# Last block of an eight-core mixer kernel: order of normalisations, loads and stores, and the final tile's scaling

## The diff under test

In the conv phase of the last block, the two tiles left over from block 2 are now normalised in groups 0 and 1 (as in the blocks before); they were normalised in conv group 2 and in gate group 0. SyncE issues the three residual loads of the last block before the stores of those two tiles. The copies of the last two conv rows (`ncp`) go from VectorE to ScalarE, after the conv groups. For the last tile VectorE multiplies by g into `og` (the memory of `xc[0]`), while ScalarE squares; ScalarE then multiplies `og` by the root. The normalisation of the tile before it comes behind these on VectorE.

```diff
--- before.py
+++ after.py
@@ -316,6 +316,8 @@
 
     st_end = stat[:, 180:184]
 
+    og = xc[0]
+
     def x_rows(b, i):
         return x_s[0:64, :] if is_smp(b, i) else x_p[(T0[b] + i) * 128:(T0[b] + i + 1) * 128, :]
 
@@ -329,10 +331,10 @@
 
     sems(*[f"full{i}" for i in range(8)], "scale")
 
-    sems("siluc", "sq", "ht_act", "aH1", "raw0", "h1", "mod_act", "t1", "c1", "sgA", "vn", "vz", "sgG", "csq")
+    sems("siluc", "sq", "ht_act", "aH1", "raw0", "h1", "mod_act", "t1", "c1", "sgA", "vn", "vz", "sgG", "csq", "ncp", "e3")
 
     sems("xn", "ht_dve", "bsp", "bsT", "lgx", "ssH", "bg", "ada", "aH0", "raw1", "sh", "shb", "h0", "beta", "mod_dve", "halo", "s", "tap1", "tap0", "bc", "vst", "vag",
-         "vrs", "vnm", "tU", "mb", "bias2", "smp", "gate", "cg", "cr", "c2", "c3", "ncs", "ncp", "eg", "er", "e2", "e3")
+         "vrs", "vnm", "tU", "mb", "bias2", "smp", "gate", "cg", "cr", "c2", "c3", "ncs", "eg", "er", "e2", "og")
 
     sems("consts", "ident", "sel", "xe", "xp", "spH", "ones", "wt", "wblk", "yA", "vp", "vS1", "vS2", "yG", "cp", "ep")
 
@@ -788,6 +790,11 @@
                         scale_v(b, i)
                     if b == SB:
                         scale_v_sample()
+            if last:
+                act.wait_ge(S["s"], ca(b, 3))
+                for jj in range(4):
+                    ins = act.copy(out=ncp_sb[:, jj, :], in_=spad[jj][:, NP[b]:NP[b] + 2])
+                ins.then_inc(S["ncp"], 1)
             for j in range(4):
                 if 1 < b < NB - 1:
                     if j == 0:
@@ -819,6 +826,11 @@
         square_c(NB - 1, 0)
         square_half(0)
         square_half(1)
+        act.wait_ge(S["ep"], 1)
+        for n in range(2):
+            sl = slice(512 * n, 512 * n + 512)
+            act.wait_ge(S["og"], n + 1)
+            act.activation(out=og[:, sl], in_=og[:, sl], func=AF.Copy, scale=st_end[:, 3:4]).then_inc(S["e3"], 1)
 
 
     def vector_program(dve):
@@ -1123,18 +1135,14 @@
                 conv_s(b, j)
                 conv_tap(b, j, 1)
                 conv_tap(b, j, 0)
-                if b == 2 or b == 3:
-                    if j == 0:
-                        out_norm(b - 2, 2)
-                        out_mean(b - 2, 3)
-                    if j == 1:
-                        out_norm(b - 2, 3)
+                if j == 0:
+                    out_norm(b - 2, 2)
+                    out_mean(b - 2, 3)
+                if j == 1:
+                    out_norm(b - 2, 3)
                 if b == SB and j == 0:
                     dve.wait_ge(S["ssH"], 4)
                 conv_b(b, j)
-                if last and j == 2:
-                    out_norm(b - 2, 2)
-                    out_mean(b - 2, 3)
                 if 1 < b < NB - 1 and j + 1 < NTS[b + 1]:
                     scale_x(b + 1, j + 1)
                 if j == (1 if last else 2):
@@ -1179,12 +1187,7 @@
                         out_mean(b - 1, j - 1)
                     if j < NTS[b - 1]:
                         out_gate(b - 1, j)
-                    if j == 0:
-                        for jj in range(4):
-                            ins = dve.tensor_copy(out=ncp_sb[:, jj, :], in_=spad[jj][:, NP[b]:NP[b] + 2])
-                        ins.then_inc(S["ncp"], 1)
-                        out_norm(b - 2, 3)
-                    else:
+                    if j > 0:
                         out_norm(b - 1, j - 1)
                 elif b > 0:
                     out_gate(b - 1, j)
@@ -1196,15 +1199,16 @@
         end_half(0)
         out_mean(NB - 1, 0)
         end_half(1)
-        out_norm(NB - 1, 0)
+
+        for n in range(2):
+            sl = slice(512 * n, 512 * n + 512)
+            dve.wait_ge(S["er"], n + 1)
+            dve.tensor_tensor(out=og[:, sl], in0=ob[TILE[(NB - 1, 1)] % 3][:, sl], in1=gf_bc[:, sl],
+                              op=ALU.mult).then_inc(S["og"], 1)
         dve.wait_ge(S["csq"], TILE[(NB - 1, 1)] + 2)
         dve.scalar_tensor_tensor(out=st_end[:, 2:3], in0=st_end[:, 0:1], scalar=EPS, in1=st_end[:, 1:2], op0=ALU.add,
                                  op1=ALU.add).then_inc(S["e2"], 1)
-        dve.wait_ge(S["ep"], 1)
-        for n in range(2):
-            o = ob[TILE[(NB - 1, 1)] % 3][:, 512 * n:512 * n + 512]
-            dve.scalar_tensor_tensor(out=o, in0=o, scalar=st_end[:, 3:4], in1=gf_bc[:, 512 * n:512 * n + 512],
-                                     op0=ALU.mult, op1=ALU.mult).then_inc(S["e3"], 1)
+        out_norm(NB - 1, 0)
 
 
     def gpsimd_program(pool):
@@ -1346,14 +1350,11 @@
                 pool.affine_select(out=Wblk[:], in_=Wblk[:], compare_op=ALU.is_ge, fill=0.0, base=0,
                                    pattern=[[0, 8], [-4, 16], [0, 4]], channel_multiplier=1).then_inc(S["wblk"], 1)
             for j in range(4 if b > 1 else 0):
-                if b == 2 or b == 3:
-                    if j + 1 < NTS[b + 1]:
-                        root_x(b + 1, j + 1)
-                    if j == 0:
-                        root_c(b - 2, 3)
+                if b < NB - 1 and j + 1 < NTS[b + 1]:
+                    root_x(b + 1, j + 1)
+                if j == 0:
+                    root_c(b - 2, 3)
                 y_a(b, j)
-                if last and j == 2:
-                    root_c(b - 2, 3)
                 if j == (1 if last else 2):
                     root_v(b, b if b <= SB else b + 1)
                     if b == SB:
@@ -1451,11 +1452,12 @@
                 store_y(b - 2, 3)
                 if 2 < NTS[b + 1]:
                     transpose_x(b + 1, 2)
-            if last:
-                store_y(b - 2, 2)
             if b > 1:
                 for i in range(3):
                     load_residual(b - 1, i)
+            if last:
+                store_y(b - 2, 2)
+                store_y(b - 2, 3)
             if b == SB:
                 sp.wait_ge(S["vS2"], 1)
                 sp.dma_start(out=nvs[:, :], in_=vnS[:, :]).then_inc(S["o_nvs"], 16)
@@ -1466,7 +1468,6 @@
             if last:
                 sp.wait_ge(S["ncp"], 1)
                 sp.dma_start(out=ncpT[:, :], in_=ncp_sb[:].rearrange("p j r -> p (j r)")).then_inc(S["o_ncp"], 16)
-                store_y(b - 2, 3)
                 for i in range(3):
                     store_y(b - 1, i)
                 continue
@@ -1485,7 +1486,7 @@
             sl = slice(512 * n, 512 * n + 512)
             sp.wait_ge(S["e3"], n + 1)
             sp.dma_start(out=y_p[(T0[4] + 1) * 128:(T0[4] + 2) * 128, sl],
-                         in_=ob[TILE[(4, 1)] % 3][:, sl]).then_inc(S[f"o_e{n}"], 16)
+                         in_=og[:, sl]).then_inc(S[f"o_e{n}"], 16)
 
         for t in range(3):
             sp.wait_ge(S[f"o_y{t}"], 16 * len([n for n in range(len(TILE) - 1) if n % 3 == t]))
```

## The computation

```python
def mixer_layer(x, c, conv_buf, w_ada, b_ada, g_norm, w_in, conv_w, g_v, b_v, w_s, b_s, w_out):
    mod = jax.nn.silu(c) @ w_ada + b_ada
    shift, scale, gate = jnp.split(mod[:, None, :], 3, axis=-1)
    h = rms_norm(x, g_norm) * (1 + scale) + shift          # (B, T, 1024)
    p = h @ w_in                                            # (B, T, 3584)
    h_a, b_a, c_a, z_a, u_b, v_b, z_b = split(p)            # 512 columns each
    s = c_a * h_a
    s_pad = jnp.concatenate([conv_buf, s], axis=1)
    conv = sum(conv_w[k] * s_pad[:, k:k + t] for k in range(3))
    y_a = b_a * conv * jax.nn.silu(z_a)
    new_buf = s_pad[:, t:]                                  # last two rows: an output
    v_n = layer_norm(v_b, g_v, b_v)
    y_b = u_b * chunk_spatial_mix(v_n, w_s, b_s) * jax.nn.silu(z_b)   # 128-row chunks
    y = jnp.concatenate([y_a, y_b], axis=-1) @ w_out
    return x + gate * y, new_buf, v_n
# y_prompt, y_sample = rms_norm(result, g_final)
```

## Baseline

| | |
|---|---|
| median of 3 runs | 329.01 us (328.71 to 329.27) |
| profiled execution, its own time | 329.27 us |
| span of the profiled execution, slowest core (7) | 327.7 us |
| spans of the eight cores | 324.3 to 327.7 us |
| busy: PE, DVE, ACT, POOL | 291.6, 210.3, 122.2, 119.8 us |
| 277 to 288 us (conv groups 0 and 1 of the last block, V): PE, DVE busy of 11.00 | 11.00, 6.10 us |
| 288 to 301 us: PE, DVE busy of 13.00 | 12.80, 8.45 us |
| 301 to 314 us (gate phase of the last block): PE, DVE busy of 13.00 | 11.85, 11.39 us |
| 314 to 328 us (tail): PE, DVE busy of 14.00 | 3.66, 9.17 us |
| stores of a tile (512 KB): issue to landing, median | 2.7 us |

### One profiled run, no edit

One profiled execution on the slowest core, in us unless ns is written; L12 is line 12 of the kernel. 1 busy time (PEld: TensorE's weight loads), 2 busy tenths in 40 slices (PEclk: granted clock), 3 DMA queues, 4 the chain that ended last, 5 costly groups with the idle time before them and its releaser, 6 DMA issues.

```text
span 327.7 us, 5983 instructions; the slowest of 8 cores (324.3 to 327.7 us)
## 1 busy us (share of the span) xinstructions
PE 291.6 (89%) x1795; PEld 150.4 (46%) x1795; DVE 210.3 (64%) x404; ACT 122.2 (37%) x219; POOL 119.8 (37%) x175
## 2 busy tenths in 40 slices
PE   0267999999796999999999999999999999999960
PEld 0144445544342444444455454446555557776520
DVE  3283545568994654528978748668864666657984
ACT  3362444474324223305453145634116342242221
POOL 7873490063651352902325334222432112221311
PEclk9999999999998999999999999999999999999996
DMA  6999999999999970899145634213390102618333
GB/s 169 322 185 167 171 168 165 156 172 157 199 215 170 176 152 14 140 227 282 76 102 156 158 132 145 75 64 95 100 231 26 32 2 89 168 51 208 100 128 128
DMA packets 24435, 46.50 MB, mean 142 GB/s; under 512 B 11090, under 2 KB 11474, under 8 KB 23892
## 3 DMA queue, kind: packets, MB, share of 16 engines
q0 software_dynamic: 8064, 21.24, 36.1%
q1 hardware_dynamic: 16340, 24.89, 27.7%
HBM read 50.76 MB, written 8.85 MB: 182 GB/s over the span
## 4 chain that ended last, share of the span: by engine, by line
PE 51%; DVE 15%; DMA 15%; issue 9%; POOL 4%; ACT 2%; DVEq 1%; SPq 1%; POOLq 0%; ACTq 0%
PE pb L456 26%; DMA wada<-wsc_l 8%; PE pb L465 6%; PE pb L471 6%; PE pb L506 5%; DVE tmp L935 5%; PE pb L507 5%; DMA xc<-x_p 5%; DVE ob L1035 2%; PE pb L542 1%; POOL xa L1213 1%; DVE st L961 1%; DMA xa<-x_s 1%; PE pb L490 1%; DVE ob L1013 1%
## 5 line engine op out<-in xcount | busy, mean ns | idle before, releaser
L456 PE MATMUL pb<-hT,win_bf 128*128 128x512 bf16 (+3 forms) x720 | 131.0, 340 | 0.0
L456 PEld LDWEIGHTS pb<-hT,win_bf 128*128 128x128 bf16 x720 | 70.2, 98 | 57.1 <-issue 2.9
L506 PE MATMUL pb<-wout_bf,yT 128*128 128x512 bf16 (+1 forms) x128 | 48.7, 380 | 2.0 <-POOL yT L1263 1.2
L507 PE MATMUL pb<-wout_bf,yT 128*128 128x512 bf16 (+1 forms) x128 | 48.5, 379 | 0.0
L1257 POOL TENSOR_TENSOR yT<-tmp,tmp 128x512 bf16<-128x512 f32 (+3 forms) x20 | 23.8, 1191 | 56.5 <-DVE tmp L948 46.4
L1263 POOL TENSOR_TENSOR yT<-tmp,tmp 128x512 bf16<-128x512 f32 (+3 forms) x20 | 22.3, 1116 | 50.8 <-DVE tmp L988 31.7
L935 DVE SCALAR_TENSOR_TENSOR tmp<-spad,pv,tmp 128x512 f32<-128x512 f32 (+2 forms) x40 | 29.4, 736 | 16.2 <-ACT tmp L689 9.6
L471 PE MATMUL pb<-wv_bf,hT 128*128 128x512 bf16 (+1 forms) x136 | 30.5, 380 | 2.1 <-DVE tmp L948 2.1
L739 ACT ACTIVATE junk<-ob 128x1024 bf16<-128x1024 f32 (+1 forms) x16 | 16.9, 1053 | 38.8 <-DVE ob L1021 38.8
L710 ACT ACTIVATE tmp<-pb 128x512 f32<-128x512 f32 (+3 forms) x20 | 10.4, 519 | 52.1 <-PE pb L456 51.6
L689 ACT ACTIVATE tmp<-spad,pv 128x512 f32<-128x512 f32 (+2 forms) x20 | 12.7, 636 | 37.5 <-DVE spad L914 20.0
(11 more groups left out here) (126 smaller groups left out, 375.5 us busy)
## 6 DMA issues: line engine op xcount, KB each, us to landing
y_p<-ob SPq DMA_DIRECT2D x15, 512.0 KB, 2.7
xc<-x_p SPq DMA_DIRECT2D x14, 512.0 KB, 8.0
xa<-x_p POOLq DMA_DIRECT2D x10, 512.0 KB, 12.6
win_bf<-win_l POOLq DMA_DIRECT2D x20, 256.0 KB, 20.7
xa<-x_p SPq DMA_DIRECT2D x8, 512.0 KB, 6.2
wada<-wsh_l POOLq DMA_DIRECT2D x8, 256.0 KB, 17.2
wout_bf<-wout_l POOLq DMA_DIRECT2D x2, 1024.0 KB, 22.1
wgate<-wgate_l POOLq DMA_DIRECT2D x2, 1024.0 KB, 32.6
```

Source lines behind the costliest of these rows:

```text
L456: ins = pe.matmul(bk[:, 0:N[b]], lhsT=wsl(m, k), rhs=hT[b % 2][:, k, 0:N[b]], start=(k == 0), stop=(k == 7))
L506: ins0 = pe.matmul(b0[r, :], lhsT=lhsT, rhs=wout_bf[:, 0, k, :], start=(k == 0), stop=(k == 7))
L507: ins1 = pe.matmul(b1[r, :], lhsT=lhsT, rhs=wout_bf[:, 1, k, :], start=(k == 0), stop=(k == 7))
```

## Forecast, written ahead of the run

It took TensorE, gapless up to about 302 us, then a nearly full VectorE and its chain of tail passes as the bound. 329.0 + 1.4 (VectorE later at the third output tile) + 0.4 (later store) = 330.8 us, range 327.6 to 332.3.

## Measured

The edit cost 0.78% of the run time.

The changed kernel takes 331.78 us (median) against 329.01 us before: 1.0078 of before, 95% interval 1.0053 to 1.0102, so 1.7 to 3.4 us slower. Medians in us are over all executions, while the ratios leave out those in which the cores of one die ran at a lower granted clock and were slower (here one of seven, 375.21 us), so that a ratio can differ a little from the quotient of the medians: without that one the median is 331.58 us, 2.57 above before.

What follows compares the result with a forecast made beforehand.

Steps and rivals of the forecast that it cites:

- The delay and the stand: Last block's conv phase: first V tile at about 290.5, not 288.0; TensorE stands about 2.0 us, later products shift 2.0 to 2.3.
- Where the freed time went: VectorE's gate phase: 2.95 us taken out (residual wait 1.30, copies 0.37, normalisation 1.28), yet VectorE is later at the third tile.
- The first mis-sized term: Third output tile of block 3: its product ends at about 309.5 instead of 307.4, making VectorE 1.4 us later there.
- The prediction's next step: After the third output tile of block 3, VectorE keeps its order to the end, so the 1.4 us lateness stays.
- The second mis-sized term: Tail: replaced passes give no gain; the store of the tile before comes 1.3 us later, costing an estimated 0.4 us.
- The rival: Statistics' delay stays hidden from TensorE: 2.95 us leave VectorE's path, the 1.15 us stand goes, about 327.0 us; faster: chance 0.27.

## Looking back

### Why the prediction was right, and what it missed

**The main cause.** The change made the kernel slower (329.01 to 331.78 us by the medians; by the ratio, 1.0078, about 2.6 us), chiefly because two passes of 1.28 us on VectorE now stand in front of the V statistics of the last block. After the V tiles TensorE has ten projection products in a row, here called P8 to P17. ScalarE can normalise the V tiles only after the statistics, and P14, the seventh of the ten, takes the PSUM bank of the first V tile. TensorE, which ran through that stretch without a gap, stands 1.84 to 2.12 us in front of P14 on every core, and all that follows comes later. With those passes put behind the statistics and all the rest of the change kept, the stand is gone and the kernel takes 328.64 us, 1.0001 of before (0.9981 to 1.0021). With those passes alone moved in the kernel before, the stand is there, and it takes 330.92 us, 1.0046 of before (1.0021 to 1.0070).

**The delay and the stand.** The prediction followed the bank: it put P14 at 288.5 us, the first V tile ready at 288.0, 2.5 us later after the change, and a stand of about 2.0 with all later products 2.0 to 2.3 us late. Measured from the start of P8, the V tiles come 2.30 us later (4.03 to 6.33), the stand is 1.85 us on the profiled core, and the mix product comes 2.29 later (8.90 to 11.19). This step was right.

**Where the freed time went.** The prediction said that the 2.95 us taken out of VectorE's gate phase would not help, since TensorE's output products come later and VectorE with them. It was so: three waits of 0.77, 1.36 and 0.94 us for those products stand where the wait for the residual tile, the copies and one normalisation stood. Even without the stand little is to be had: with the passes behind the statistics the stretch from the start of P8 to the last whole-tile residual add (that of the second last tile; the last one comes in halves) is 32.9 to 33.0 us, and the kernel before already had 33.0 on the three cores that did not wait for the residual tile, 33.5 to 33.9 on the other five. So all that was taken out of VectorE there is worth up to 0.9 us on the cores that waited, and nothing on the others.

**The first mis-sized term.** The prediction let VectorE be 1.4 us later at the third output tile of block 3; it was 1.76 (24.87 to 26.63 us after P8). It took about 2.1 us for the shift of that product, from its own 2.0 to 2.3, and the product came 2.29 later. And it let VectorE start the tile as the product ends, where it starts 0.18 us behind the end. The prediction's next step, that VectorE keeps that order to the end, was right: from there to the last whole-tile add it is 8.6 us before and after.

**The second mis-sized term, and its reason.** For the tail the prediction took the replacement as even and put 0.4 us on the later store of the second last tile, an estimate for which it gave no row. The tail cost 0.97: the final scaling starts 7.25 us after the last whole-tile residual add instead of 6.28, on every core, and from there to the end of the span it is 4.7 to 4.8 us before and after, so the store cost nothing that shows. What costs is GpSimd's last root: 0.55 us before, 1.46 after, because the normalisation moved behind it runs beside it on VectorE. With that normalisation left out, the root took 0.55 us again, the scaling started 0.92 us earlier after the add, and the kernel took 330.70 us, 1.0053 of before (1.0027 to 1.0079). The prediction looked at the order of passes on VectorE and ScalarE and had no term for GpSimd: it left the root as it was before the change, where VectorE was idle beside it. The trace of before showed the cost elsewhere: on all eight cores a GpSimd product over 128x256 took 1.57 us beside such a normalisation, and 0.72 or 0.73 elsewhere in the last block. So the 0.4 us was luck: it brought the forecast closer for a reason that the runs don't show, and without it the sum would have been 330.4 us.

The sum by rows, from the slowest core before to the slowest core after: the stretch from P8 to the last whole-tile add grows from 33.47 to 35.23 us, 1.76, and the tail by 0.97, together 2.7 us where 1.8 was forecast and about 2.6 measured (1.7 to 3.4). The tail's share is told by the rows alone; by time it isn't settled, since with the new tail alone the kernel took 1.0013 of before, with an interval from 0.9995 to 1.0030.

**The other side.** The rival, that the statistics' delay stays hidden from TensorE and the kernel ends at about 327.0 us, needed more slack than the 0.5 us between the V tile's end and P14. What would have come even then was less: with the passes behind the statistics and no stand at P14 the kernel takes 328.64 us. TensorE's products then set when the third output tile is gated; of TensorE's stand in front of the last slice of the last output product of block 3, which that rival let go (1.15 us), 0.62 remains; and the tail's 0.97 remains.

### What to carry to other kernels

Before work is moved into a phase where an engine looks half idle, follow what stands behind it in that engine's order to the next buffer that the bounding engine takes: here VectorE was busy 6.10 of 11.00 us, but the slack to TensorE's next bank was 0.5 us. Place such work behind the last thing the bounding engine waits for; the same two passes made the stretch from P8 to the last whole-tile add 2.3 us longer in front of the V statistics (35.2 to 35.5 us) than behind them (32.9 to 33.0). And for a short operation on the last chain, look at what runs beside it on the other engines, not only at what stands before it.

### What the runs showed of the hardware

A root of one column on GpSimd (128x1, f32) takes 0.55 us with VectorE idle beside it, and 1.46 us where VectorE runs a pass over 128x1024 f32 with two tiles in SBUF as inputs at the same time: so on all eight cores, in the changed kernel and with the new tail alone, and 0.55 with that pass taken away. It ends 0.41 us after VectorE's pass (323.96 against 323.55). The Trainium skill, page "SBUF — State Buffer", section "Who interferes with whom", says that a VectorE instruction with two SBUF inputs contends with a GpSimd instruction that reads SBUF, and that one with at most one SBUF input, outside the 2-port modes, does not. The trace agrees on both: in the kernel before, the same root beside the gating of an output product (one input in PSUM, one in SBUF) took 0.55 us, as these rows of its core 7 show, GpSimd in the first fence and VectorE in the second.

```profile
308.93 0.55 POOL L1248 TENSOR_TENSOR stat<-stat,mhalf 128x1 f32<-128x1 f32 x1
```
```profile
308.67 0.68 DVE L1013 TENSOR_TENSOR ob<-pb,gate_p 128x512 f32<-128x512 f32 x1
```

The other case stood in the trace of the kernel before as well, on a GpSimd product (core 7, VectorE's row first): 1.57 us beside a normalisation, and 0.73 for the next such product, at 296.89 us, beside passes with an input in PSUM.

```profile
291.76 1.28 DVE L1035 SCALAR_TENSOR_TENSOR ob<-ob,stat,gf_bc 128x1024 f32<-128x1024 f32 x1
...
292.05 1.57 POOL L1257 TENSOR_TENSOR yT<-tmp,tmp 128x256 bf16<-128x256 f32 x1 [5.24 <-DVE tmp L948]
```
